# Norm, heads, merge and router of an encoder layer in one block

### Which function is being tuned?

```python
h = _rmsnorm(x, norm_mix)                       # x: 1024 tokens x 1024
x = x + _mixer(h, positions, w_in, ...)
h = _rmsnorm(x, norm_ffn)
x = x + _expert_choice_moe(h, w_router, w_gate, w_up, w_down)   # 16 experts, 128 tokens each, width 2816
return _rmsnorm(x, norm_final)

# _mixer: proj = h @ w_in gives q, k (4 heads x 128), v, gate (4 heads x 256) of two branches, and gate_logits
# retention: q, k rotated by position; per chunk of 128 tokens, forward and backward:
scores = jnp.einsum('bhncd,bhnsd->bhncs', q, k) * decay_mask
intra = jnp.einsum('bhncs,bhnse->bhnce', scores, v)
kv = jnp.einsum('bhncd,bhnce->bhnde', k_w, v)   # then a prefix over chunks: s = dec * s + kv
inter = jnp.einsum('bhncd,bhnde->bhnce', q_w, s_prev)
# GLA: the same with decays from log_sigmoid(ga @ w + b) / 16, summed along the chunk (cumsum)
ret = norm(ret) * ret_norm * silu(rg); gla = norm(gla) * gla_norm * silu(gr)
g_ret, g_gla = jnp.split(jax.nn.sigmoid(gate_logits), 2, axis=-1)
merged = g_ret * (ret @ w_branch_ret) + g_gla * (gla @ w_branch_gla)
return merged @ w_out
# router: affinity = softmax(h @ w_router); each expert takes its 128 best tokens
```

### Which lines change?

The blocks ahead of the experts become one block, `mixer`, and its heads a list in Python (no hardware loop): head 0 to 3 retention, 4 to 7 GLA. Weights come in blocks of 1024 values per partition (512 KB) through two raw slots and three split slots. `experts` and `normalize_output` stay. In the list `blocks`, A is q or k, B half of v's rows, C the silu gate (transposed now, 512 token columns per product), E a head's rows of the branch matrix, L the low rank of GLA's gate, R and G the merge gates (transposed), O the pieces of w_out.

- Each head's branch product is made right after it (128 x 512 tiles, 16 units) beside the next head's v; ScalarE copies a unit into one of four staging slots and POOL stores it to DRAM, or adds it there for a branch's second to fourth head. At the end the sums are read back, multiplied by the gates and split; they are already transposed for w_out.
- The next head's q and k stand between the state products.
- The rotation is two partition-shifted copies on ScalarE instead of a matrix product; GLA's cumulative sum is 16 scans on VectorE instead of a triangular product.
- q and k of head 0 start after four tiles of the norm.
- The second norm's gain is folded into the router's weights; h itself (norm_mid) is written for tiles 4 to 7 after the softmax.

```diff
-            with sp.Fori(0, HEADS) as h:
-                for n, tile in enumerate((B, C, DD, A)):
...
+    for hd in range(HD):
+        if hd:
+            units += [("E", hd - 1, u) for u in range(16)]
+            blocks += [("E", hd - 1, 0), ("B", hd, 0), ("B", hd, 1), ("E", hd - 1, 1)]
...
+        if hd + 1 < HD:
+            units += [("A", hd + 1, i) for i in range(4)]
+            blocks += [("A", hd + 1, 0), ("A", hd + 1, 1)]
...
+        if hd == HEADS - 1:
+            units += [("L", 0, 0), ("L", 0, 1)]
+            blocks += [("L", 0, 0)]
+        units += [("C", hd, i) for i in range(4)]
+        blocks += [("C", hd, 0), ("C", hd, 1)]
...
+            def load(n):
...
+                if n >= RAW:
+
+                    sp.wait_ge(w_split, n - RAW + 1)
...
+            def add_sum(hd, u):
...
+                wait_proj_taken(pool, ("E", hd, u))
+                dst = sums[hd // HEADS][j, :, half * HALF:(half + 1) * HALF]
+                if hd % HEADS:
+
+                    pool.wait_ge(summed[n % 4], 16 * ((n - 16) // 4 + 1))
+                    pool.dma_start(dst, stage[:, n % 4], accum_op=ALU.add).then_inc(summed[n % 4], 16)
...
+            def split_high():
+                n = next(split)
+                s, width = n % SLOTS, block_width(n)
+                act.wait_ge(w_loaded[n % RAW], 16 * (n // RAW + 1))
+                if n >= SLOTS:
+                    wait_block_used(act, n - SLOTS)
...
+            def take_sum(hd, i):
+                u, n = ("E", hd, i), 16 * hd + i
+                wait_proj(act, u)
+                if n >= 4:
+
+                    act.wait_ge(summed[n % 4], 16 * (n // 4))
+                proj_took(nc.scalar.activation(stage[:, n % 4], proj_bank(u)[:], ACT.Copy), u)
...
+            for hd in range(HD):
+                nxt = hd + 1
+                gla = not is_ret(hd)
+                split_high()
+                if hd:
+                    for u in range(16):
+                        take_sum(hd - 1, u)
+                        if gla and u in (1, 3, 5, 7):
+                            decay_exps(hd, u // 2)
+                        if u == 7:
+                            split_high()
+                            take_v(hd, 0)
+                            take_v(hd, 1)
...
+                if not gla:
+                    take_keys(hd)
+                take_v(hd, 3)
+                split_high()
+                split_high()
+                if hd:
+                    split_high()
+                for i in range(4):
+                    if nxt < HD:
+                        take_qk(nxt, i)
...
+            def sum_gate(k):
+                one = cst[:, C_ONE:C_ONE + 1].to_broadcast([P, P])
+                for n in range(NT):
+                    to, of = curve[:, k, n * P:(n + 1) * P], tmp[:, k, n * P:(n + 1) * P]
...
+                    ins = nc.vector.tensor_tensor_scan(to, one, of, 0.0, ALU.mult, ALU.add)
...
+                split_low()
+                split_low()
+                if hd:
+                    split_low()
+                take_scores(hd)
+                for i in range(4):
+                    step_state(hd, 2 * i)
...
+                gate_flip(hd, 2)
+                low_of_flip(hd, 1)
+                low_of_flip(hd, 2)
+                if decays:
+                    sum_gate(1)
+                    middle(0)
+                    middle(1)
+                gate_flip(hd, 3)
+                low_of_flip(hd, 3)
...
+            def branch(hd, i):
+
+                u, e, half, j = ("E", hd, i), i // 8, (i % 8) // 4, i % 4
+                w, dst = part(("E", hd, e)), begin_proj(u)
+                if i in (0, 4):
+                    pe.wait_ge(lit_used, nth_lit["C", hd, 2 + half] + 1)
+                product(nc, dst[:], w, oT, lambda a, kc: a[:, kc * HALF + j * P:kc * HALF + (j + 1) * P],
+                        lambda a, kc: a[:, kc, half * HALF:(half + 1) * HALF], chunks=2).then_inc(proj_done, 1)
...
+                    for i in range(8):
+                        branch(hd - 1, i)
+                        if i in (5, 7):
+                            project_v(hd, (i - 5) // 2)
...
+                turn_keys(hd)
+                project_v(hd, NT - 1)
+                score(hd)
+                for i in range(4):
+                    state(hd, 2 * i)
+                    if 2 * i + 1 < NT - 1:
+                        state(hd, 2 * i + 1)
+                    if nxt < HD:
+                        project_qk(nxt, i)
...
+                outputs(hd)
+                if HEADS <= nxt < HD:
+                    turn_gate(nxt)
+                project_lit(("C", hd, 0))
+                project_lit(("C", hd, 1))
+                flip(hd, 0)
+                project_lit(("C", hd, 2))
+                flip(hd, 1)
+                flip(hd, 2)
+                project_lit(("C", hd, 3))
+                flip(hd, 3)
```

More of the change, by code:

```diff
@@ L1 @@
+import itertools
 from contextlib import ExitStack
@@ L109, in product @@
     return last
-def normalize_input(nc, sems, x_in, x, norm_mix, consts, cst, hT):
-    with ExitStack() as ctx:
[L115 to L209, removed]
@@ L212, in heads @@
[L212 to L237, removed]
-        w_part = [[sb(f"w_part{i}{k}", [P, KC, COLS], F32R) for k in range(2)] for i in range(2)]
-        qk_raw = sb("qk_raw", [P, 2, SEQ])
-        o_n = qk_raw[:].rearrange("p w n -> p (w n)").rearrange("p (n e) -> p n e", e=DV)
-        v_sb = sb("v", [P, NT, DV])
-        g_sb = sb("g", [P, NT, DV])
-        curve = sb("curve", [P, 2, SEQ])
-        tmp = sb("tmp", [P, 2, SEQ])
-        tmp_flat = tmp[:].rearrange("p w n -> p (w n)")
-        n_dir = 1 if ret else 2
-        qd = sb("qd", [P, n_dir, SEQ])
-        kd = sb("kd", [P, n_dir, SEQ])
-        qw = sb("qw", [P, 2, SEQ])
-        kw = sb("kw", [P, NT, 2, DK])
-        kw_flat = kw[:].rearrange("p n w d -> p (n w d)")
-        states = sb("states", [P, 2, NT - 1, DV])
-        probs = sb("probs", [P, NT, P])
-        m_stage = sb("m_stage", [P, 2, 2, COLS])
-        stats = sb("stats", [P, NT, 6])
@@ new lines, in _ @@
+            act.wait_ge(const_in, 32)
+            square(0)
+            root(0)
+            for t in range(1, NT):
+                square(t)
+                root(t)
+                h_high_of(t - 1)
+                if t == 2:
+                    split_high()
+                if t == 3:
+                    split_high()
+            h_high_of(NT - 1)
+            split_high()
+            act.wait_ge(table_in, 48)
+            chain.link(nc.scalar.activation(lt[:, 0], lg[:], ACT.Abs))
+            chain.link(nc.scalar.activation(lt[:, 0], lt[:, 0], ACT.Exp, scale=-1.0))
@@ new lines, in _ @@
+            first = 6.28125
+            second = 253.0 * 2.0 ** -17
+            third = 2 * np.pi - first - second
+            for piece in (first, second, third):
+                chain.link(nc.vector.scalar_tensor_tensor(out=ang, in0=turns, scalar=-piece, in1=ang,
+                                                          op0=ALU.mult, op1=ALU.add))
+            cosine, over = curve[:, 0, :], tmp[:, 1, :]
+            chain.link(nc.vector.tensor_scalar(cosine, ang, np.pi / 2, None, ALU.add))
@@ L772, in _ @@
+            dve.wait_ge(exped, 1)
+            chain.link(nc.vector.tensor_reduce(peak[:, 1, :], logit[:], AX_X, ALU.add))
+            chain.link(nc.vector.reciprocal(peak[:, 2, :], peak[:, 1, :]))
+            nc.vector.tensor_tensor(logit[:], logit[:], wide(peak[:, 2, :]), ALU.mult).then_inc(softmaxed, 1)
+            for t in range(4, NT):
+                norm_mid(t)
         @block.tensor
         def _(pe):
[L774 to L781 removed]
@@ new lines, in project_v @@
+            def project_v(hd, t):
+                lower, upper = part(("B", hd, 0)), part(("B", hd, 1))
+                if hd and t % 2 == 0:
+                    pe.wait_ge(out_normed, 4 * (hd - 1) + t // 2 + 1)
+                for kb, w in enumerate((lower, upper)):
+                    last = product(nc, out[:, t, :], hT, w, lambda a, kc: a[:, 4 * kb + kc, t * P:(t + 1) * P],
+                                   lambda a, kc: a[:, kc * DV:(kc + 1) * DV], chunks=4, start=kb == 0, stop=kb == 1)
+                last.then_inc(v_done, 1)
```

1778 lines of the change are left out of this document (958 added, 820 removed).

### Where does the old version spend its time?

How to read it: one execution, slowest core, us unless ns; L and a number is a source line. 1 busy time by engine, 2 the same in 40 slices (tenths; PEclk the granted TensorE clock), 3 DMA queues, 4 the chain that set the end, 5 groups by cost and what they waited for, 6 DMA issues and landing times. The chain is left out here.

```text
span 3144.4 us, 43373 instructions
## 1 busy us (share of the span) xinstructions
PE 2855.5 (91%) x16538; PEld 2543.0 (81%) x16538; DVE 1913.9 (61%) x1852; ACT 1598.8 (51%) x1360; POOL 170.6 (5%) x179
## 2 busy tenths in 40 slices
PE   3999999799999969998269999999999999999994
PEld 3988888698888959998258888888888888888884
DVE  6224223242524343332578888888888888889895
ACT  5212222242342521111147778787777777777774
POOL 0000000000000001110000000000000000000000
PEclk9999999899999989998579999999999999999997
DMA  2111111211111134322449999999999999999995
GB/s 95 48 62 38 58 55 34 63 48 48 38 58 49 40 122 140 103 78 97 187 172 374 374 387 379 379 390 378 376 387 375 382 386 384 376 385 376 382 376 196
DMA packets 242020, 681.58 MB, mean 217 GB/s; under 512 B 16083, under 2 KB 81619, under 8 KB 241909
## 3 DMA queue, kind: packets, MB, share of 16 engines
q1 hardware_dynamic: 228340, 633.74, 53.7%
q0 software_dynamic: 13568, 46.15, 4.8%
HBM read 642.08 MB, written 37.75 MB: 216 GB/s over the span
## 5 line engine op out<-in xcount | busy, mean ns | idle before, releaser
L1492 DVE TENSOR_TENSOR e_part<-e_raw,e_part 128x2048 fp32r<-128x2048 f32 (+2 forms) x576 | 1197.0, 2111 | 192.4 <-ACT e_part L1442 191.2
L1442 ACT ACTIVATE e_part<-e_raw 128x2048 fp32r<-128x2048 f32 (+2 forms) x576 | 1009.1, 1773 | 313.5 <-PE e_y_ps L1614 171.1
L1634 PE MATMUL e_gate_ps<-e_part,e_xgT 128*128 128x512 f32 (+1 forms) x2304 | 496.8, 373 | 1.5 <-DVE e_xgT L1497 1.5
L1614 PE MATMUL e_y_ps<-e_part,e_actT 128*128 128x512 f32 x2112 | 497.6, 392 | 0.0
L1634 PE MATMUL e_up_ps<-e_part,e_xgT 128*128 128x512 f32 (+1 forms) x2304 | 489.0, 371 | 0.0
L1634 PEld LDWEIGHTS e_gate_ps<-e_part,e_xgT 128*128 128x128 f32 x2304 | 423.1, 189 | 62.8 <-issue 1.9
L1634 PEld LDWEIGHTS e_up_ps<-e_part,e_xgT 128*128 128x128 f32 x2304 | 421.7, 188 | 59.8
L1614 PEld LDWEIGHTS e_y_ps<-e_part,e_actT 128*128 128x128 f32 x2112 | 392.8, 188 | 79.2
L106 PE MATMUL m_proj<-m_w_part,m_xT 128*128 128x256 f32 x2304 | 283.9, 287 | 27.1 <-DVE m_xT L1134 25.9
L106 PEld LDWEIGHTS m_proj<-m_w_part,m_xT 128*128 128x128 f32 x2304 | 282.5, 195 | 27.5 <-DVE m_xT L1134 27.5
L106 PE MATMUL gla_proj<-gla_w_part,hT_high 128*128 128x256 f32 x1536 | 284.1, 288 | 0.0
(11 more groups left out here) (280 smaller groups left out, 2467.0 us busy)
## 6 DMA issues: line engine op xcount, KB each, us to landing
e_raw<-in_w_down_dram SPq DMA_DIRECT2D x160, 1024.0 KB, 7.2
e_raw<-in_w_gate_dram SPq DMA_DIRECT2D x128, 1024.0 KB, 7.9
e_raw<-in_w_up_dram SPq DMA_DIRECT2D x128, 1024.0 KB, 8.6
e_raw<-in_w_gate_dram SPq DMA_DIRECT2D x64, 768.0 KB, 8.8
e_raw<-in_w_up_dram SPq DMA_DIRECT2D x64, 768.0 KB, 6.0
e_raw<-in_w_down_dram SPq DMA_DIRECT2D x32, 512.0 KB, 5.7
ret_w_raw<-in_w_in_dram SPq DMA_DIRECT2D x12, 1024.0 KB, 5.8
gla_w_raw<-in_w_in_dram SPq DMA_DIRECT2D x12, 1024.0 KB, 5.7
```

The lines of the kernel that those rows point to most:

```text
L1442: nc.scalar.activation(part[k % PARTS][0][:, 0:size(k)], raw[k % RAW][:, 0:size(k)], ACT.Copy).then_inc(w_high, 1)
L1492: nc.vector.tensor_tensor(part[k % PARTS][1][:, 0:size(k)], raw[k % RAW][:, 0:size(k)], part[k % PARTS][0][:, 0:size(k)], ALU.subtract).th ...
L1614: ins = nc.tensor.matmul(y_ps[:, half, :], actT[i % 2][xi][:, c, :], w[wi][:, j * D + 512 * half:j * D + 512 * half + 512], start=(i, c, x ...
L1634: ins = nc.tensor.matmul(dst[:, half, 0:half_wide], xgT[xi][:, kc, :], w[wi][:, j * wide + half * half_wide:j * wide + (half + 1) * half_w ...
```

### How fast was the old version?

| | us |
|---|---|
| median of 3 runs (3148.04 to 3149.79) | 3149.11 |
| the profiled execution | 3146.16 |
| its span, first to last instruction | 3144.4 |
| TensorE busy | 2855.5 (91%) |
| VectorE busy | 1913.9 (61%) |
| ScalarE busy | 1598.8 (51%) |
| first weight load of the experts, after the span's start | 1521.86 |

### What was expected?

TensorE's order bounds the work ahead of the experts' first load: 100.0 start + 1167.2 products + 24.1 tail + 125 waits and half clock = 1416.3 against 1521.9, so 3040.6 profiled, 3043 median; range 2985 to 3095.

### Faster or slower?

The kernel now needs 3.1% less time.

The changed kernel takes 3051.06 us (median of 4 runs, 3048.03 to 3055.88) against 3148.57 for the kernel before (4 runs, 3146.85 to 3149.79): ratio 0.969, 95% interval 0.9675 to 0.9709. The profiled execution of it took 3055.88, the highest of its four, with a span of 3054.0.

A forecast was written before the change was run, and what follows sets the result against it.

The forecast's parts named there:

- Start, 100.0: Until the first v product: 100.0 us against 89.7 before, the norm's overlap lost to the table chain; bounds 85 to 115.
- (a): After v tile 7 of each head: TensorE idles while splits and the third block's load precede take_scores; 70.2 us in all.
- (b): From head to head: ScalarE's first sum copies queue behind last flip and split; 0.7 before heads 1 to 3, 2.1 us.
- (c): Before each of four GLA heads: gate activations, table loads, scans and passes delay ScalarE and VectorE; 5.6 each, 22.4 us.
- (d): GLA key copies hold the third key unit, 0.7 x 4; late split for merge-gate units 14 and 15, 3.1; together 5.9 us.
- Tail, 24.1: Last router tiles, turns, softmax, then norm_mid of tiles 4 to 7 and the last h_mid store before expert loads: 24.1 us.
- products at 1167.2: TensorE's products between start and tail, from 512-column units to four router tiles, counted at measured paces: 1167.2 us together.
- half clock at 24: Half clock behind stops: 2.5 us for each of seven load waits, 1.5 for each of four GLA-head waits; 24 us.
- 1: Branch sums through staging slots: round trip near 11 us, six us a head, 3091 us; chance 0.13.
- 3: Staging slots pace the whole branch phase, kernel slower than before; at a 17 us round trip 3229 us; chance 0.05.
- 2 (load wait covered): After the last v tile: take_scores or the block comes early enough, wait and its clock go, 2956 us; chance 0.13.
- 4: q and k between states do not save waits, since states wait for scores; already in the sum, no separate chance.

The follow-up runs named there:

- the run with the order changed: Changed kernel with h_mid stores of the first half ahead of later x_mid stores and three w_out evacuations per quarter ahead of a split: 3034.1 us, ratio 0.965.
- all orders together: Changed kernel with the four order edits tried (tables, scores, last v tiles, stores and evacuations) and six more, nothing left out: 2917.3 us, ratio 0.927 to the kernel before.

### Why was the prediction right, and where it was off?

The mechanism was right and the time within the range: 3043 forecast, 3051.06 measured. Against the profiled execution the miss is +15.3 (3055.9, forecast 3040.6), and it lies ahead of the first load: 1431.3 instead of 1416.3. By the steps of the sum:

- *Start, 100.0:* measured 99.1. The overlap of the norm was lost as described (a 24.0 us stop), and the run with the tables earlier shows that the table chain did it.
- *(a) load wait, 70.2:* measured 3.21, 8.70, 8.81, 5.52, 8.80, 9.18, 8.90, 12.97, together 66.1 (63.9 as idle time). The chain of the timeline above is the one written down, with a load of 4.3 for 5.0; in GLA heads the stop ends with the first two masks, which free the bank of the third score unit. Head 3 needs 5.5 rather than 7.8, and head 7 13.0 rather than 10.1: there the block's load landed 8.4 us after its issue, beside six of the eight 512 KB loads that POOL issues for the retention sums. Those I had priced by their issue in POOL's queue only.
- *(b) 2.1:* 0.91 three times, 2.7. *(c) 22.4:* stops of 1.2 (before three of the four heads), 2.6 and 1.6 (before all four), 20.6. A scan's record is 0.40 us long, where I took 0.35; in a row VectorE is busy for 21.0/64 = 0.33 with each. The estimate by the Trainium skill ("DVE: opcode table, instruction layouts, handler registers and perf-mode slots", section "Datapath and trigger behaviour") was 0.43, a little above the record. *(d) 5.9:* the stop before merge gate 14 is 3.28 (3.1 forecast), that of the GLA keys 0.62 in each of four heads (0.7 forecast), 5.8 together.
- *The step that failed is the tail and what stands ahead of it.* I gave w_out's 384 products no wait at all. It has four: 3.29 before its first product (it waits for the last piece of the merged matrix), then 3.54, 2.95 and 1.99 at the turns of its quarters, 11.8 together. In the 3.54 and 2.95 the evacuation stands on VectorE behind a split that waits for the quarter's last product. This is the queue reasoning of (a), not applied here. Then 6.56 us at the first turn of tile 4. Timeline:
```profile
1393.00 3.04 SPq L402 DMA_DIRECT2D x_mid<-m_x_mid  x3
1396.09 32.13 SPq L405 DMA_DIRECT2D h_mid<-m_h  x8
1399.79 0.63 ACT L706 ACTIVATE m_h<-m_x_mid 128x512 f32<-128x512 f32 x1 [20.92 <-DMA h_mid<-m_h]
...
1401.14 1.09 PE L1373 MATMUL m_work<-cst,m_x_mid 128*128 128x128 f32 x4 [6.18 <-ACT m_xT L715]
```
  ScalarE waits 20.9 us for a store that stands in SP's queue behind stores whose data isn't there yet. I had taken this queue's last landing into the sum, and not its order. The run with the order changed shows both: the stops go, and 17 us with them.
- *Tail, 24.1:* the last turns and router tiles ran at half clock (0.50 from 1401.1 to 1423.1 us), and from the end of that stop to the end of the softmax it took 21.9 us instead of 15.1; softmax to load took 8.2 for 9.0. Moving the norm ahead of the softmax gave 5.4 of that back, so its reason was right.
- What remains, products at 1167.2 and half clock at 24, comes out 3 us below the forecast: 15.0 - (-0.9 - 4.1 + 0.6 - 1.8 - 0.1 + 11.8 + 6.6 + 6.8 - 0.8). That is about what the count itself adds, since each stop so counted holds the pace of one product. The paces are those of the forecast: (1.60 - 0.28)/11 = 0.120 for the twelve v products in the timeline of head 4, (5.72 - 0.39)/23 = 0.232 (0.229 forecast) for w_out's last 24. The half clock was not measured apart from them.

The rivals: 1 and 3 fall, a sum lands in 4.1 to 4.7 us, and plain stores change nothing. 2 (load wait covered) did not happen in this kernel but is what the reordered ones do: 2996 with the scores and the last v tiles moved, where I had 2956. Of the 66.1 us 17 were still there (3.2 in head 0 and 3.45 in four heads), and the half clock behind the stops was worth less than the 17 us I gave it. 4 was in the sum, and the run with the states in a row confirms it: the interleaving saves 10 us elsewhere and nothing of the wait.

Where the 97 us came from: 40.6 is what the hardware loops cost the kernel before, shown on it directly. In the same trace TensorE stands idle for 14.8 us at the change from the retention block to the GLA block and for 25.9 at the change to the merge, and the changed kernel has neither. The rest, fewer and wider products against some 100 us of new waits, is a difference of sums that no single run takes apart.

### What carries over to other kernels?

When a kernel becomes one long list on each queue, walk every queue once for each buffer that comes free late, the DMA-issuing queue and the quiet tail included: most stops here were an instruction standing behind another that waited for something later. Write short loops out where the trace shows a stop without a releaser at their turns. And before interleaving to hide a latency, find what the first instruction of the interleaved stretch waits for.

### What did the runs show of the hardware?

- With all orders together TensorE has its full clock in one stretch from 114.7 to 1244.0 us (PEclk 1.00), though stops of 0.9 to 1.65 us remain in its heads; they cost their own length and no more. With stops of 2.6 and 3.45 left in them, the run with the last v tiles earlier has 0.97 over its heads. Length alone does not decide it: a stop of 2.6 us is followed by half clock there (0.50 from 545.5 to 548.9 us), while the same stop leaves the changed kernel at full clock (1.00 from 704 to 715).
- The clock also fell without a stop. In head 4 of the changed kernel TensorE is busy throughout (3.50 of 3.50 us from 670.0 to 673.5) with the products of the next head's GLA gate, which have 33 rows instead of 128, and is then granted half its clock (0.50 from 673.6 to 680.3).
- In the kernel before, a turn of a hardware loop cost 6.8 us (40.6 over six turns): TensorE's stop and the half clock behind it.
- The 256 KB stores of the sums (three heads of four accumulate) land in 4.1 and 4.7 us in the median, 9.7 at most, and in 2.3 in the median once all are plain. With four staging slots the difference changed no time.
